# Two small copies in the delta-rule stages: taps ahead of a weight split, gate rows on ScalarE

## What was changed

VectorE copies the taps ahead of the weight split of chunk `n0 + 4` and no longer behind it. The gate rows are copied by ScalarE, as its first instruction after the gates product, and no longer by VectorE. The semaphores are counted anew: the taps have one of their own, and ScalarE's copy is the first of three steps that `gd_ga` counts.

```diff
-    gd_cwT, gd_cw = gp("taps_and_gates_turned", 2), gp("taps_and_gates_copied", 2)
-    gd_g, gd_ga = gp("decay_input_and_log_decay", 2), gp("beta_tanh_and_decay_logs", 2)
+    gd_cwT, gd_cw = gp("taps_and_gates_turned", 2), gp("taps_set", 1)
+    gd_g, gd_ga = gp("decay_input_and_log_decay", 2), gp("gates_copied_beta_tanh_decay_logs", 3)
...
         gates_product(pe, n0 + 2, 3)
-        done(gd_cw, 1)
+        done(gd_ga, 0)
+        done(gd_cw, 0)
         gates_turned(pe, g_ab, 3, SEQ).then_inc(gd_cwT.sem, 1)
...
             if u == 2:
+                nc.scalar.copy(g_ab, ps[0:16, 3, 0:SEQ]).then_inc(gd_ga.sem, 1)
                 done(gd_g, 0)
                 nc.scalar.activation(g_beta[:], gate_in[:, :, 8:16], ACT.Tanh, scale=0.5).then_inc(gd_ga.sem, 1)
...
-        split_low(dve, n0 + 4)
         wait_params(dve, i)
         done(gd_cwT, 0)
         nc.vector.tensor_copy(conv_w[:], ps[:, 2, 0:96].rearrange("p (j f) -> p j f", j=4)).then_inc(gd_cw.sem, 1)
-        dve.wait_ge(weights_used, n0 + 3)
-        nc.vector.tensor_copy(g_ab, ps[0:16, 3, 0:SEQ]).then_inc(gd_cw.sem, 1)
+        split_low(dve, n0 + 4)
         done(gd_cwT, 1)
         nc.vector.tensor_tensor(g_g[:], gate_in[:, :, 0:8], dt_b.unsqueeze(1).to_broadcast([P, TT, HN]), ALU.add).then_inc(gd_g.sem, 1)
```

More of the change, by code:

```diff
@@ L2226, in sums @@
             done(gd_g, 1)
-            done(gd_ga, 0)
+            done(gd_ga, 1)
             for t in range(TT):
@@ L2762, in gdn_vector @@
         nc.vector.tensor_copy(conv_w[:], ps[:, 2, 0:96].rearrange("p (j f) -> p j f", j=4)).then_inc(gd_cw.sem, 1)
-        dve.wait_ge(weights_used, n0 + 3)
-        nc.vector.tensor_copy(g_ab, ps[0:16, 3, 0:SEQ]).then_inc(gd_cw.sem, 1)
+        split_low(dve, n0 + 4)
         done(gd_cwT, 1)
         nc.vector.tensor_tensor(g_g[:], gate_in[:, :, 0:8], dt_b.unsqueeze(1).to_broadcast([P, TT, HN]), ALU.add).then_inc(gd_g.sem, 1)
-        done(gd_ga, 1)
+        done(gd_ga, 2)
         ch.link(nc.vector.scalar_tensor_tensor(out=g_g[:], in0=g_g[:], scalar=0.0, in1=g_ln[:], op0=ALU.max, op1=ALU.add))
```

## The program it belongs to

```python
def causal_conv(x, w):
    width, t = w.shape[0], x.shape[1]
    xp = jnp.pad(x, ((0, 0), (width - 1, 0), (0, 0)))
    return sum(xp[:, j:j + t] * w[j] for j in range(width))

def gdn_mixer(h, w_in, conv_w, a_log, dt_bias, norm_g, w_out):
    proj = h @ w_in
    qkv = jax.nn.silu(causal_conv(proj[..., :GDN_QKV], conv_w))
    ...
    a = proj[..., GDN_QKV + GDN_HEADS * GDN_DV:GDN_IN - GDN_HEADS]
    bt = proj[..., GDN_IN - GDN_HEADS:]
    ...
    g = -jnp.exp(a_log.astype(jnp.float32)) * jax.nn.softplus((a + dt_bias).astype(jnp.float32))
    beta = jax.nn.sigmoid(bt.astype(jnp.float32))
    o = gated_delta_rule(q, k, v, g, beta)
    ...
```

## The kernel as it stood

| | before |
|---|---|
| median of 3 executions (lowest to highest) | 2585.54 us (2585.24 to 2598.27) |
| the profiled execution, its span | 2586.81 us, 2584.3 us |
| TensorE matmuls busy | 2476.4 us, 96% of the span |
| VectorE busy | 1511.8 us, 59% |
| ScalarE busy | 1060.4 us, 41% |
| weight splits on VectorE (L410) | 363, 813.9 us |
| weight conversions on ScalarE (L403) | 363, 687.1 us |

### One profiled run, no edit

How to read it: one execution, slowest core, us unless ns; L and a number is a source line. 1 busy time by engine, 2 the same in 40 slices (tenths; PEclk the granted TensorE clock), 3 DMA queues, 4 the chain that set the end, 5 groups by cost and what they waited for, 6 DMA issues and landing times.

```text
span 2584.3 us, 42834 instructions
## 1 busy us (share of the span) xinstructions
PE 2476.4 (96%) x18854; PEld 2265.4 (88%) x18854; DVE 1511.8 (59%) x2048; ACT 1060.4 (41%) x1303; POOL 137.2 (5%) x166
## 2 busy tenths in 40 slices
PE   8999799999999799989999999999998999999998
PEld 8999569999999479979988989799897998998897
DVE  5456455465464565558655555765676555865654
ACT  4333344334333443336234444443465434533432
POOL 0001000000010000001110000100001000011000
PEclk9999689999999699999999999999999999999999
DMA  7569115556567045554225555455544555322553
GB/s 251 180 188 205 60 56 195 190 180 196 184 186 198 17 140 193 181 155 120 93 98 182 183 170 160 134 194 182 176 156 136 191 194 171 115 85 97 172 193 116
DMA packets 320808, 405.36 MB, mean 157 GB/s; under 512 B 48688, under 2 KB 281232, under 8 KB 320624
## 3 DMA queue, kind: packets, MB, share of 16 engines
q1 hardware_dynamic: 314960, 383.50, 47.0%
q0 software_dynamic: 5664, 19.13, 2.6%
HBM read 401.55 MB, written 1.05 MB: 156 GB/s over the span
## 4 chain that ended last, share of the span: by engine, by line
PE 85%; DVE 7%; issue 3%; ACT 3%; POOL 1%; DMA 0%; SPq 0%; DVEq 0%; POOLq 0%; ACTq 0%
PE ps L416 25%; PE ps L417 25%; PE ps L418 25%; PE ps L2214 2%; ACT w_hi L403 1%; DVE w_lo L410 1%; PE ps L1049 1%; DVE ws L1289 1%; PE ps L709 1%; DVE ws L756 1%; DVE ws L1277 1%; PE ps L2256 1%; DVE x L1431 0%; DVE small L760 0%; PE ps L707 0%
## 5 line engine op out<-in xcount | busy, mean ns | idle before, releaser
L410 DVE TENSOR_TENSOR w_lo<-raw,w_hi 128x2048 fp32r<-128x2048 f32 (+2 forms) x363 | 813.9, 2267 | 161.4 <-ACT w_hi L403 161.2
L403 ACT CAST w_hi<-raw 128x2048 fp32r<-128x2048 f32 (+2 forms) x363 | 687.1, 1894 | 499.0 <-PE ps L418 412.4
L416 PE MATMUL ps<-aT_hi,w_hi 128*128 128x256 f32 x2840 | 808.7, 285 | 0.0
L417 PE MATMUL ps<-aT_lo,w_hi 128*128 128x256 f32 x2840 | 804.6, 283 | 0.0
L418 PE MATMUL ps<-aT_hi,w_lo 128*128 128x256 f32 x2840 | 804.6, 283 | 0.0
L416 PEld LDWEIGHTS ps<-aT_hi,w_hi 128*128 128x128 f32 x2840 | 543.6, 191 | 4.8 <-DVE w_lo L410 0.2
L417 PEld LDWEIGHTS ps<-aT_lo,w_hi 128*128 128x128 f32 x2840 | 543.8, 191 | 3.7
L418 PEld LDWEIGHTS ps<-aT_hi,w_lo 128*128 128x128 f32 x2840 | 543.6, 191 | 0.5
L416 PE MATMUL ps<-w_hi,h_hi 128*128 128x512 f32 x928 | 363.9, 392 | 5.5 <-DVE h_lo L1547 4.2
L417 PE MATMUL ps<-w_lo,h_hi 128*128 128x512 f32 x928 | 363.0, 391 | 0.0
L418 PE MATMUL ps<-w_hi,h_lo 128*128 128x512 f32 x928 | 361.8, 390 | 0.0
(11 more groups left out here) (363 smaller groups left out, 2053.3 us busy)
## 6 DMA issues: line engine op xcount, KB each, us to landing
raw<-in_mlp_w SPq DMA_DIRECT2D x128, 1024.0 KB, 5.4
raw<-in_ffn_wd SPq DMA_DIRECT2D x44, 1024.0 KB, 4.9
raw<-in_ffn_wg SPq DMA_DIRECT2D x43, 1024.0 KB, 5.3
raw<-in_ffn_wu SPq DMA_DIRECT2D x43, 1024.0 KB, 5.3
raw<-in_gdn_w_in SPq DMA_DIRECT2D x32, 1024.0 KB, 5.7
raw<-in_mlstm_w_in SPq DMA_DIRECT2D x12, 1024.0 KB, 5.5
raw<-in_diff_w_in SPq DMA_DIRECT2D x12, 1024.0 KB, 5.2
raw<-in_w_in SPq DMA_DIRECT2D x8, 1024.0 KB, 6.5
```

The source lines that it names most:

```text
L403: nc.scalar.copy(used_part(hi_slot(n), n), used_part(raw[:, n % RAW, :], n)).then_inc(hi_ready, 1)
L410: nc.vector.tensor_tensor(used_part(lo_slot(n), n), used_part(raw[:, n % RAW, :], n), used_part(hi_slot(n), n).bitcast(F32), ALU.subtract) ...
L416: nc.tensor.matmul(dst, l_hi, r_hi, start=start, stop=False)
L417: nc.tensor.matmul(dst, l_hi, r_lo, start=False, stop=False)
```

## Forecast, written ahead of the run

The prediction took TensorE to bound the two delta-rule stages, stopping for VectorE's gate copy. 3.6 us from shorter waits plus 0.7 us for the clock made about 4.3 us less: 2581.2 us, range 2577.5 to 2585.5.

## Timing with the edit

New time over old: 0.9969, so close to no change.

Over 20 executions each, the changed kernel took 2584.77 us (median; 2578.19 to 2591.01) and the kernel before 2593.85 us (2584.40 to 2600.06). The medians lie 9.1 us apart. The ratio, which is not simply that of the medians, is 0.9969, with a 95% interval of 0.9958 to 0.9980: 8.0 us faster, 5 to 11 by the interval. The median of 2585.54 us in the table of before was that of its first three executions.

What follows compares the result with a forecast made beforehand.

Steps and rivals of the forecast that it cites:

- The wait is queueing on VectorE: Ahead of the gate transposes, both delta-rule stages: TensorE waits 5.0 us for a 0.40 us copy queued behind VectorE's weight split.
- ScalarE is idle and can copy at once: After the gates product: ScalarE, idle 3.46 us, copies the gate rows; TensorE waits 0.7 instead of 2.5 us, saving 3.6 us.
- The taps copy costs nothing ahead of the split: On VectorE ahead of the weight split: the taps copy moves into idle time and costs nothing.
- The gate chain: From VectorE's bias behind the split: starts 0.9 us earlier instead of 1.8; TensorE's product of some 6 us prevents a new wait.
- The clock: a coin toss in the second stage: TensorE behind the second stage's stop: a shorter stop may spare 1.4 us of slow clock, counted as 0.7 us.
- The strongest way to the other side: Late gate chain stalls TensorE at the sums, clock dips in both stages: about 2587 us; no separate chance given.
- The predicted time, 2581.2 us: Whole kernel: 2581.2 us, range 2577.5 to 2585.5; chance 0.95 of lying within 0.5%.

## Afterwards

### Why the prediction was right in direction and too small

The main cause of the outcome: TensorE stood still ahead of the gate transposes for 2.50 us in each of the two stages, because VectorE made its two small copies only behind a weight split of 2.29 us. Now it stands still for 0.45 us: 4.1 us less in both stages together. Executions of both kernels with equal mean granted clock differ by 4.1 us too. Behind the long stop TensorE's clock fell to half in 4 of 6 stages, at 1.3 to 1.5 us each time; behind the short one it did so in none of 6. In the stretches right behind the transposes that adds an estimated 1.9 us, 6.0 us in all, 0.23%. From the change to the end of the kernel, though, three traces with a long stop and three of the changed kernel differ by only 4.6 us on average, so the clock's share is not settled. The comparison gave 8.0 us (ratio 0.9969, 0.9958 to 0.9980), and two more comparisons of the same kernels 5.4 and 6.7 us, where 4.3 us were forecast.

- *The wait is queueing on VectorE.* Right, and both parts of the change are needed. With the gate copy on ScalarE but the taps copy put back behind the weight split, TensorE still stopped for 4.5 us in both stages together and the ratio was 1.0003 (0.9987 to 1.0020). With the taps copy moved alone, it stopped for 4.6 us.
- *ScalarE is idle and can copy at once; 0.7 us of wait stay, 3.6 us go.* Right in kind, 0.5 us too small: the copy took 0.36 us, 0.45 us of wait stayed, 4.1 us went.
- *The taps copy costs nothing ahead of the split.* Right: VectorE was idle for 4.32 us before it and for 2.02 us behind it.
- *The gate chain (VectorE's bias on the turned gates and what follows, up to the sums on TensorE) starts only 0.9 us earlier, and still no new wait comes at the sums.* Right. The bias now starts 4.84 us behind the taps transpose (1167.97 less 1163.13) where it started 5.80 us behind it (1158.81 less 1153.01), 0.96 us earlier, and TensorE did not wait at the sums. When both copies were left on VectorE ahead of the split instead, the bias came later and TensorE waited 0.3 us at the sums in each stage; the ratio was 0.9991 (0.9971 to 1.0011).
- *The clock: a coin toss in the second stage, worth 0.7 us.* This is the step that failed, by its size. The price was read well (1.4 us, measured 1.3 to 1.5 us), but it was counted for one stage, because the one trace showed it in one. In the three kernels whose stop was 2.25 to 2.50 us (before, and with either of the two copies moved alone) the clock fell in 4 of 6 stages, in the first stage too. With the stop filled by 20 matmuls whose result is not used, and in three traces of the changed kernel, it fell in 0 of 8. In the two stages that makes the term some 1.9 us and the sum 6.0 us where 4.3 us was forecast. How much of it the whole kernel keeps stays open, as the same untouched code differs by up to 3.5 us between these traces: from the first sums to the second taps transpose, 1020.45 us with the taps copy moved alone, 1023.08 us before and up to 1023.91 us with the change.
- *The strongest way to the other side, a late gate chain with a wait at the sums and the clock down in both stages,* did not come. The kernel with both copies on VectorE shows that it was near: it had the wait at the sums, and the clock down behind it in both stages.
- *The predicted time, 2581.2 us,* stood on the median of three executions, 2585.54 us, of which two were near the fast end of what the kernel does: 20 gave a median of 2593.85 us, and two more sets of 35 and 23 gave 2591.08 and 2592.30 us. That the measured 2584.77 us lie in the range of 2577.5 to 2585.5 us is luck: a larger gain met a later start.

What of the 8.0 us is more than 6 is not explained by anything in the touched stages, and its cause stays open. Up to the taps transpose, ahead of the first changed instruction, the same code took between 1153.0 us (before) and 1163.1 us (changed) in the two first traces, and 1157.2 and 1160.4 us in two further executions of the changed kernel. From there to the end those three took 1425.4, 1425.3 and 1424.7 us, against 1431.3 us before, and against 1428.4 and 1429.6 us in the two kernels with one copy moved alone. That the surplus came from such unequal executions is argued from this; the first 20 executions of the kernel before list no clock.

### What to carry to other kernels

A small copy that the busiest engine waits for should not stand behind a large instruction in another engine's queue: look for an idle engine whose order lets it come first, and move everything else that the same wait needs, since one copy left behind held nearly all of it (4.5 or 4.6 of 5.0 us). When a stop of the matmul engine goes, count what its clock does behind the stop in every place where the stop occurs, and as a chance from several traces; then see whether the rest of the kernel keeps the gain. Where executions scatter more than the change is worth, compare stretches that begin at the change, in several traces of each kernel, and executions of equal mean clock. One pair of traces gave 5.9 us here where the averages of three gave 4.6.

### What the runs showed of the hardware that was not expected

One idle stop of 2.25 to 2.50 us, between stretches in which TensorE was busy throughout, was followed by a stretch at half clock in 4 of 6 cases; filled with 20 matmuls at the same length, in 0 of 2 cases. Where the clock falls differs between executions of one kernel: the same instructions ahead of the change ended 5.9 us apart in three traces of the changed kernel (1157.22 to 1163.13 us at the first taps transpose). Its 44 executions spread over 15 us, the slow ones at a mean granted clock of 0.968 and the fast ones at 0.975. The Trainium skill, page "TensorE: Matmul & The Clock Gate", section "What's actually happening", says that the gate's clockwork runs free and does not start anew with a kernel, so that the number of slow matmuls differs from run to run. The traces agree in that the same code differs between executions by those 5.9 us; what makes it differ no run here shows.
